# GLA steps of a hybrid decoder: the first half of the v projection is issued ahead of the log-gate sums on TensorE

**Trace summary.** The page is one execution under the profiler, slowest core; times in us unless marked ns, Lnnn a source line. Parts: engine busy times, 40 slices in busy tenths (PEclk is TensorE's granted clock), DMA queues, the critical chain, the costliest instruction groups (busy, mean ns, idle before and its releaser), DMA issues. The chain is left out here.

```text
span 2063.3 us, 29632 instructions; the slowest of 8 cores (2031.5 to 2063.3 us)
## 1 busy us (share of the span) xinstructions
PE 1621.5 (79%) x9411; PEld 914.0 (44%) x9448; DVE 1044.3 (51%) x1800; ACT 850.5 (41%) x1977; POOL 336.8 (16%) x293
## 2 busy tenths in 40 slices
PE   1387746887888769888887299975737999999998
PEld 1233323555555525555554055532333555454553
DVE  2267764565565525555645022212433766576668
ACT  4478824554555426666655022210252213032135
POOL 0011112333333310212121022210001010000000
PEclk9999967886888859889988599987857999999999
DMA  3510012002000061211110900015005142231414
GB/s 118 126 18 1 1 20 37 21 23 42 22 22 22 27 105 29 61 42 62 42 62 31 143 1 1 1 46 161 11 12 72 21 62 31 32 46 16 56 20 165
DMA packets 89713, 94.38 MB, mean 46 GB/s; under 512 B 5774, under 2 KB 77198, under 8 KB 89478
## 3 DMA queue, kind: packets, MB, share of 16 engines
q0 software_dynamic: 44768, 37.28, 13.1%
q1 hardware_dynamic: 44796, 55.21, 8.5%
HBM read 107.23 MB, written 22.52 MB: 63 GB/s over the span
## 5 line engine op out<-in xcount | busy, mean ns | idle before, releaser
L115 PE MATMUL pb<-h2T,wsl 128*128 128x416 bf16 x1760 | 312.6, 341 | 14.0 <-DMA wsl<-w_ffn_in 14.0
L115 PEld LDWEIGHTS pb<-h2T,wsl 128*128 128x128 bf16 x1760 | 172.7, 98 | 153.7 <-issue 18.2
L124 DVE TENSOR_TENSOR x<-x,pb 128x512 f32<-128x512 f32 (+1 forms) x180 | 123.0, 686 | 136.7 <-PE pb L115 90.8
L121 ACT ACTIVATE preF<-pb 128x416 f32<-128x416 f32 x110 | 57.2, 520 | 319.8 <-PE pb L115 319.8
L115 PE MATMUL pb<-wsl,aT 128*128 128x512 bf16 (+1 forms) x777 | 172.4, 380 | 1.4 <-issue 1.0
L124 DVE TENSOR_TENSOR sg<-pb,sg 128x416 f32<-128x416 f32 x80 | 47.4, 592 | 198.3 <-ACT sg L121 198.3
L115 PEld LDWEIGHTS pb<-wsl,aT 128*128 128x128 bf16 (+1 forms) x792 | 75.5, 97 | 97.8 <-issue 8.6
L115 PE MATMUL pb<-hT,wsl 128*128 128x416 bf16 x480 | 99.3, 370 | 17.5 <-ACT pre L121 13.0
L121 ACT ACTIVATE sg<-pb 128x416 f32<-128x416 f32 x80 | 41.4, 517 | 173.1 <-PE pb L115 173.0
L124 DVE TENSOR_TENSOR aT<-gu,pb 128x416 bf16<-128x416 bf16 x110 | 62.6, 587 | 94.0 <-PE pb L115 54.9
L132 DVE SCALAR_TENSOR_TENSOR cvf<-preF,wcfT,cvf 128x2064 f32<-128x2064 f32 x44 | 104.2, 2368 | 4.9 <-DVE cvf L132 0.5
(11 more groups left out here) (296 smaller groups left out, 3196.3 us busy)
## 6 DMA issues: line engine op xcount, KB each, us to landing
wsl<-w_ffn_in POOLq DMA_DIRECT2D x22, 512.0 KB, 7.6
xst<-xp SPq DMA_DIRECT2D x16, 512.0 KB, 3.2
Sg<-sg SPq DMA_DIRECT2D x16, 512.0 KB, 4.3
ng_s<-Sgn SPq DMA_DIRECT2D x16, 512.0 KB, 3.1
x<-xp SPq DMA_DIRECT2D x16, 512.0 KB, 22.3
y_p<-preF SPq DMA_DIRECT2D x16, 512.0 KB, 2.7
wsl<-w_ffn_out POOLq DMA_DIRECT2D x6, 768.0 KB, 8.1
Sd<-sd SPq DMA_DIRECT2D x16, 256.0 KB, 3.4
```

The lines of the kernel that those rows point to most:

```text
L115: return pe.matmul(out, lhsT=lhsT, rhs=rhs, start=first, stop=last)
L121: return act.activation(out=out, in_=in_, func=func, **kw)
L124: return dve.tensor_tensor(out=out, in0=in0, in1=in1, op=op)
```

**Timings so far.**

| | us |
|---|---|
| median of 3 runs | 2059.73 (2058.91 to 2063.93) |
| the profiled execution | 2064.78 |
| its span, slowest core (core 0) | 2063.3 |
| spans of the eight cores | 2031.5 to 2063.3 |
| PE busy over the span | 1621.5 (79%) |
| VectorE / ScalarE busy over the span | 1044.3 (51%) / 850.5 (41%) |

**Task.**

```python
lg = log_sigmoid(lrb @ w_gk2 + b_gk) / 16
Bc = cumsum(lg)                       # the sums of the log gates
attn = tril( (q*exp(Bc)) @ (k*exp(-Bc)).T )
o  = (q*exp(Bc)) @ S + attn @ v       # v = h @ W_v, 1024 columns (two halves of 512)
S  = S*exp(bl) + (k*exp(bl - Bc)).T @ v      # bl: the last row of Bc
o_b = rmsnorm(o) * silu(rb)           # rb = h @ W_r
# decode, one step for each of 16 sequences:
S = S*exp(lt) + k v^T ;  out = q . S
```

**Patch.** In each step that prepares a tile, the fill of the first half of v moves from behind the sums to in front of them. In the first preparing step it also stays behind the wait for the decode gates (`b_ad`). The order of the fills among themselves, the banks, the order on the other engines, and all data are the same.

```diff
                 if prep:
                     if Q == 0:
                         pe.wait_ge(b_ad, 1)
+                    pe_fill(("v", Q, 0))
                     pe_sums(Q)
-                    pe_fill(("v", Q, 0))
                 if rec:
                     pe_o(R)
                     pe_khv(R, 0)
```

**After the run.** Run time went up by 0.62%.

The changed kernel took 2075.56 us (median of 5 runs) where the kernel before took 2062.07 us in the same comparison. The ratio is 1.0062, with a 95% interval of 1.004 to 1.0084: it is slower by about 13 us.

The account below looks back on a forecast made before the run. No engine was taken as full; a chain through ScalarE and VectorE closes each step. A delay of 1.1 us in 16 steps gave 17.6 us, taken as 17 us net with clock effects: 2077 us, between 2066 and 2088.

Parts of the forecast that it names:

- The chain, not the load, closes the step: GLA stage's preparing steps: no engine is full; a chain through ScalarE and VectorE closes each step, leaving the delay no slack.
- The last link of the loop: End of each preparing step: the delay ends in the decode copy, which releases the next sums, repeating 16 times.
- The mis-sized term: 1.1 us per step: Before the sums: v's fill of 1.7 us covers a 0.6 us wait, so the sums start 1.1 us later.
- The wait for the state update: TensorE before the second state product: already waits 0.23 us, reaches it earlier and waits some 1.6 us more.
- The extra cost at the lower clock: Steps at the lower clock: the fill is longer too and costs perhaps 2 us.
- a TensorE that idles more may be granted a higher clock: TensorE's clock: more idling may bring a higher clock, giving back part of the cost; 17 us net taken.
- The way to the other side: VectorE and ScalarE slack absorbs the delay, 0.6 us gained in 16 steps, about 2050 us; faster by over 0.3%: 0.07.

**Why the prediction was right.**

**The direction and the size held.** Predicted was 2077 us, 17 us more than before; measured were 2075.56 us and a ratio of 1.0062 (13 us). The main cause: the eight matmuls of v stand in front of the sums, take 1.7 us, and cover a gap of only some 0.7 us. The sums start 0.99 us later against the decode products of the same step (3.42 instead of 2.43 us behind their start). ScalarE's exponentials and VectorE's khat, k and q products wait for the sums, and VectorE takes the state update only behind them. TensorE had already waited 0.23 us for that update, so nothing was left to take up the delay: the step at the full clock grew by 0.92 us, from 18.35 to 19.27 us. With the state update taken ahead of khat on VectorE and all else as in the changed kernel, TensorE's wait for it vanished and the step fell by 1.56 us to 17.71 us, with the sums as late as without that edit (3.43 us behind the decode products' start); on the kernel before, the same edit took only 0.12 us off the step. In total time the kernel with both edits took 2058.84 us (ratio to the kernel before 0.9991), and the one with the state update first alone 2053.11 us (ratio 0.995).

**The chain, not the load, closes the step.** The prediction said that the step is closed through ScalarE and VectorE and that the delay meets no slack. TensorE's busy time over the span stayed the same (1621.5 and 1622.1 us) while the time rose; ScalarE's idle time before the first exponential rose from 2.67 to 3.60 us, 0.93 us, and the step at the full clock by 0.92 us: the delay went through undiminished. The Trainium skill, "PSUM — Partial Sum Buffer" ("Engine vs sequencer instructions"), says that the queues of ScalarE and VectorE are strict first-in, first-out. The trace agrees: in the changed kernel the products for the state update ended at 917.32 us (916.94 and 0.38), VectorE then stood idle for 0.51 us ahead of the k product at 918.46 us, waiting for ScalarE, and the update still took its turn only at 919.67 us, behind khat, k and q.

**The last link of the loop was another one.** The prediction let the delay end in ScalarE's copy of the decode output, which would again release the next sums. In the changed kernel that copy is over at 912.89 us and the sums start at 914.03 us, and TensorE's wait for it, 6.5 us in 13 waits before, is gone. The delay is handed on by TensorE's own order: decode products, fill of v, sums. The sum of 1.7 less 0.6 us is the same whichever of the two closes the loop.

**The mis-sized term: 1.1 us per step.** It was put together as 1.7 us of fill less 0.6 us of wait. Measured is 0.92 us. The gap that the fill covers is 0.73 us: from the start of the decode products to the sums were 2.43 us, and to the start of the fill are 1.70 us now. It holds TensorE's wait and a short rest that no row names as one. Another 0.07 us was won between sums and first exponential (2.53 to 2.46 us). 16 x 0.92 is 14.7 us, where 17.6 us were forecast.

**The wait for the state update** was forecast at some 1.6 us more; it grew by 1.72 us. This growth is not the loss. It was 0.43 us with two matmuls ahead, 0.86 us with four and 1.72 us with eight, each time just the work moved away from between the sums and the state product, and with two the step did not grow at all. The loss is what remains when the gap of 0.73 us is taken off: 0.99 us, less the 0.07 us above.

**The extra cost at the lower clock didn't come.** The prediction gave steps at the lower clock about 2 us each and set against it that a TensorE that idles more may be granted a higher clock, which no row of the kernel before showed. Over ten steps and 8 cores the mean step stood 1.36 us above the shortest before and 1.28 us after, at a granted clock of 0.916 and 0.919: neither a cost nor a return worth a number. The forecast had let the two terms nearly cancel (17.6 us to 17 us), so the error in them hardly moved it; no row supported that balance, and that it came out so was luck. That the new wait hides part of the slower matmuls is a possible reason; it was not isolated.

**The way to the other side** was a delay absorbed by slack in VectorE and ScalarE, with 2050 us. No slack was there for eight matmuls. With four of the eight ahead of the sums the delay was 0.13 us, the step at the full clock 18.40 us and the ratio of the time 0.9978 (0.9964 to 0.9991). With two ahead the step was 18.34 us and the ratio 1.0025 (1.0008 to 1.0042).

**What stays open.** The difference between mean and shortest step was 1.36 us before, and 2.03, 1.09, 2.05 and 0.87 us in the four other kernels (two ahead, four ahead, eight ahead with the state update first, state update first alone), at granted clocks of 0.886, 0.934, 0.900 and 0.944. These differences decide the sign of results of a few us, and they are why both edits together end 8 us above the state update first alone, although their step at the full clock is 0.52 us shorter. Of four falls of the clock that were looked at, three set in within about 1.5 us of the end of one of TensorE's waits for VectorE; the fourth came 5 us behind such a wait and about 1 us behind one for the decode copy, and the same waits stand in steps without a fall. What in each order makes the clock fall for long or short stretches was not tried; the loss of the change itself doesn't hang on it.

**What to carry to other kernels.**

Before moving work into a wait, compare its length with the wait: what is longer delays what hangs on the next piece of work, and the first thing to look at is which engine idles for exactly that result (here ScalarE, 2.67 us in a step at the full clock). If a part fits, move only the part; four of eight matmuls cost 0.05 us at the full clock where eight cost 0.92. And look for a work item that stands behind the delayed one only by program order: taking the state update ahead of khat removed the whole wait, and alone, without the fill moved, it gave the lowest ratio here (0.995). Don't read the loss off the new wait: it grew by 0.43 us with two matmuls ahead, where the step at the full clock lost nothing.

**What was not expected of the hardware.**

TensorE's clock moved the result by as much as the edits did. All the kernels here do the same arithmetic, and over ten steps their mean granted clock went from 0.886 to 0.944, with mean steps of 20.37 us (two ahead) and 19.10 us (state update first alone), while the steps at the full clock of these two differ by only 0.11 us (18.34 and 18.23). In the low stretches the granted clock is 0.50, the 1.2 GHz level, and a v fill took 3.57 instead of 1.89 us. So a gain or loss below 0.3% in such a kernel should be read from the step at the full clock and from the clock in two separate numbers, as the kernel with two matmuls ahead shows: no loss at the full clock, 5 us in the total.
